# Sixteen runs of 64 KB with 4096 unread bytes after each, in place of one contiguous block of weights

**Profiler page.** The page is one execution under the profiler, slowest core; times in us unless marked ns, Lnnn a source line. Parts: engine busy times, 40 slices in busy tenths (PEclk is TensorE's granted clock), DMA queues, the critical chain, the costliest instruction groups (busy, mean ns, idle before and its releaser), DMA issues.

```text
span 1140.5 us, 12534 instructions; the slowest of 8 cores (1127.9 to 1140.5 us)
## 1 busy us (share of the span) xinstructions
PE 886.0 (78%) x5014; PEld 432.9 (38%) x5014; DVE 190.6 (17%) x391; ACT 183.8 (16%) x365; POOL 132.2 (12%) x339
## 2 busy tenths in 40 slices
PE   4458888998999998989997767666666666666665
PEld 0016766555666654555642222221122212211222
DVE  0002333222222312223221103000000000000003
ACT  0002332312222212222221001100000000000002
POOL 3110240202101001010112000211011101110110
PEclk9978999999899999999999999999999999999999
DMA  9999999999999999999999999999999999999995
GB/s 264 330 331 332 336 320 335 328 337 329 329 337 328 336 336 334 334 337 333 334 339 331 330 332 329 331 332 340 334 336 333 334 334 330 336 338 334 314 336 207
DMA packets 55985, 373.85 MB, mean 328 GB/s; under 512 B 6738, under 2 KB 8446, under 8 KB 12792
## 3 DMA queue, kind: packets, MB, share of 16 engines
q1 hardware_dynamic: 54408, 369.95, 97.1%
q0 software_dynamic: 1088, 2.89, 1.0%
q10 hardware_dynamic: 432, 0.22, 0.1%
HBM read 371.19 MB, written 1.84 MB: 327 GB/s over the span
## 4 chain that ended last, share of the span: by engine, by line
DMA 78%; PE 18%; DVE 1%; ACT 1%; issue 1%; SPq 0%; ACTq 0%; DVEq 0%
DMA raw<-in_w 78%; PE bank L1395 17%; DVE w_lo L1127 1%; PE bank L1554 1%; ACT w_hi L935 1%; PE bank L1401 0%; DVE r L1127 0%; ACT row_buf L935 0%; SPq L703 0%; SPq L697 0%; ACT probs L1081 0%; PE bank L1646 0%; ACT k_swap L935 0%; DVE va L1127 0%; DVE rstd L1127 0%
## 5 line engine op out<-in xcount | busy, mean ns | idle before, releaser
L1395 PE MATMUL bank<-raw,rows 128*64 128x512 f32 x1152 | 280.4, 607 | 93.0 <-DMA raw<-in_w 92.9
L1395 PE MATMUL bank<-u_lo,w_hi 128*128 128x266 f32 x512 | 155.0, 303 | 24.0 <-DVE w_lo L1127 20.9
L1395 PEld LDWEIGHTS bank<-raw,rows 128*64 128x64 f32 x1152 | 72.0, 136 | 251.2 <-DMA raw<-in_w 114.8
L1395 PE MATMUL bank<-raw,c_silu_of 128*32 128x512 f32 x768 | 128.8, 684 | 44.3 <-DMA raw<-in_w 41.4
L1395 PE MATMUL bank<-u_hi,w_lo 128*128 128x266 f32 x512 | 149.6, 292 | 0.0
L1395 PE MATMUL bank<-u_hi,w_hi 128*128 128x266 f32 x512 | 149.5, 292 | 0.0
L1395 PEld LDWEIGHTS bank<-u_lo,w_hi 128*128 128x128 f32 x512 | 100.0, 195 | 65.2 <-issue 55.2
L935 ACT ACTIVATE row_buf<-bank 128x512 f32<-128x512 f32 (+1 forms) x77 | 45.2, 588 | 486.5 <-PE bank L1395 486.5
L1395 PE MATMUL bank<-raw,hidden 128*64 128x512 f32 x352 | 85.9, 604 | 43.8 <-DMA raw<-in_w 43.8
L1127 DVE TENSOR_TENSOR w_lo<-raw,w_hi 128x1024 fp32r<-128x1024 f32 x64 | 79.0, 1238 | 180.7 <-ACT w_hi L935 180.7
L1183 DVE TENSOR_REDUCE added<-bank 128x168 f32<-128x336 f32 x41 | 20.7, 505 | 488.7 <-PE bank L1554 488.6
(11 more groups left out here) (269 smaller groups left out, 523.3 us busy)
## 6 DMA issues: line engine op xcount, KB each, us to landing
raw<-in_w SPq DMA_DIRECT2D x336, 1024.0 KB, 12.5
raw<-in_w SPq DMA_DIRECT2D x24, 512.0 KB, 10.9
x<-in_x SPq DMA_DIRECT2D x1, 2128.0 KB, 24.9
consts<-in_consts SPq DMA_DIRECT2D x1, 656.0 KB, 11.7
state<-in_state POOLq DMA_DIRECT2D x1, 512.0 KB, 13.6
out_ret_prompt<-state_p SPq DMA_DIRECT2D x1, 512.0 KB, 9.2
out_ret_sample<-state SPq DMA_DIRECT2D x1, 512.0 KB, 9.5
out_kv_new<-kv_own SPq DMA_DIRECT2D x1, 336.0 KB, 5.9
```

Of the source, the lines that this page charges most:

```text
L1395: return nc.tensor.matmul(out, lhsT, rhs, start=start, stop=stop, skip_group_check=True)
```

**Old kernel.**

| | before |
|---|---|
| time, median of three runs | 1144.31 us (1140.28 to 1145.63) |
| the profiled execution, its own time | 1142.3 us |
| span of its slowest core (core 7) | 1140.5 us |
| spans of the eight cores | 1127.9 to 1140.5 us |
| median of cores 0 to 3, of cores 4 to 7 | 1130.8 us, 1137.2 us |
| busy share: PE, DVE, ACT, POOL | 78%, 17%, 16%, 12% |
| bytes moved by the core's 16 DMA engines | 373.85 MB, mean 328 GB/s |
| granted TensorE clock, mean of core 7 | 0.979 |

**Reference program.**

```python
mod = silu(cond) @ w_ada + b_ada                     # 2048 -> 6*2048
u = x * (1 + sc1) + sh1
qa, ka, va, fa, qr, kr, vr, gr, ga, gb = split(u @ w_in)
oa = forgetting_attention(qa, ka, va, logf, past)
ob = groupnorm(retention(rope(qr), rope(kr), vr, state)) * silu(gr)
merged = sigmoid(ga) * (oa @ w_pa) + sigmoid(gb) * (ob @ w_pb)
x = LN(ALPHA * x + g1 * (merged @ w_o))
u2 = x * (1 + sc2) + sh2
a, b = split(u2 @ w_up)                              # 2048 -> 2*5632
h = gelu(causal_dwconv3(a)) * b
x = LN(ALPHA * x + g2 * (h @ w_down))
```

**Patch.** The blocks of `ada`, `q`, `g`, `pa`, `pb`, `a` and `b` are laid out anew in memory. Eight rows (16384 elements, 64 KB) are followed by 1024 elements (4096 bytes) that no load reads, so that a block spans 16 x 68 KB = 1088 KB. Up to 16 blocks of one matrix, next to each other in that matrix, are packed behind one another, at the place of the first of them to be used; the memory order is thus no longer the order of use in every place. The blocks of the tiles, of `o` and of `down` keep their form. One load still brings one block of 1 MB, to the same buffer, in the same order and under the same waits; its source now has three dimensions, 16 x 8 x 2048 (before: 128 x 2048).

```diff
+RUN, GAP = P // 16 * CW, 1024
+STRETCH = P * CW // RUN * (RUN + GAP)
+BATCH = 16
...
+def batch_of(unit):
+    kind, index, first = unit
+    pairs = CHUNKS_OF.get(kind, 8) // 2
+    count = pairs * GROUPS_OF[kind]
+    begin = (pairs * index + first) // BATCH * BATCH
+    return pairs, begin, min(BATCH, count - begin)
...
+def with_gaps(kind, pairs, begin, count):
+    blocks = -(-count * STRETCH // (P * CW))
+    at = np.arange(blocks * P * CW, dtype=np.int32).reshape(blocks, P, CW)
+    no = begin + np.minimum(at // STRETCH, count - 1)
+    run, inside = at % STRETCH // (RUN + GAP), np.minimum(at % (RUN + GAP), RUN - 1)
+    inside += RUN * run
...
+def places():
+    units, at, blocks = [], {}, 0
+    for m, u in enumerate(UNIT_KEYS):
+        if u[0] in TILES + KMAJOR:
+            units.append(layout(u))
+            at[m] = blocks, None
+            blocks += 1
+        elif m not in at:
+            pairs, begin, count = batch_of(u)
+            units.append(with_gaps(u[0], pairs, begin, count))
+            for n in range(count):
+                group, pair = (begin + n) // pairs, (begin + n) % pairs
+                at[UNIT_AT[u[0], group, pair]] = blocks, n * STRETCH
+            blocks += units[-1][3]
+    return units, at
...
                 for to, unit, row in LOADS[m]:
-                    if row is None:
-                        sp.dma_start(raw[SLOT[m]][:], a["w"][unit, :, :]).then_inc(landed[SLOT[m]], 16)
+                    block, ahead = PLACE[unit]
+                    if ahead is not None:
+                        run = flat_w[block * P * CW + ahead:block * P * CW + ahead + STRETCH
+                                     ].rearrange("(e w) -> e w", w=RUN + GAP)[:, 0:RUN]
+                        if RUN > CW:
+                            run = run.rearrange("e (r c) -> e r c", c=CW)
+                        sp.dma_start(raw[SLOT[m]][:], run).then_inc(landed[SLOT[m]], 16)
+                    elif row is None:
+                        sp.dma_start(raw[SLOT[m]][:], a["w"][block, :, :]).then_inc(landed[SLOT[m]], 16)
                     else:
-                        half = a["w"][unit, row:row + HALF, :].rearrange("q (r c) -> (q r) c", r=2)
+                        half = a["w"][block, row:row + HALF, :].rearrange("q (r c) -> (q r) c", r=2)
```

More of the change, by code:

```diff
@@ L115, in weave @@
     return units + [whole("down", NFF - 1)]
+GROUPS_OF = {"ada": 24, "qr": 2, "qa": 2, "gr": 2, "ga": 4, "gb": 4, "pa": 4, "pb": 4, "a": NFF, "b": NFF}
 CHUNKS_OF = {"pa": 4, "pb": 4}
@@ L163, in layout @@
     return (kind, (head, 0, at, CH * c + col % CH), 0, 1)
-UNITS = [layout(u) for u in UNIT_KEYS]
+def batch_of(unit):
[10 more added lines that the diff above has]
+    inside += RUN * run
+    index = [n.astype(np.int16) for n in (no // pairs, no % pairs, inside // CW, inside % CW)]
+    return (kind, tuple(index), 0, blocks)
+def places():
[13 more added lines that the diff above has]
+    return units, at
+UNITS, PLACE = places()
 MOVED = ("c", "u_rows", "ln_c", "oa", "ob", "merged", "u2", "hidden")
@@ L684, in build @@
         block = ctx.enter_context(nc.Block())
+        flat_w = a["w"].rearrange("u p c -> (u p c)")
         @block.sync
```

**Outcome.** Slower: a run takes 37.5% more time than it did.

| | before | after |
|---|---|---|
| time, median of five runs | 1144.15 us | 1572.49 us (1565.35 to 1581.9) |
| ratio, with its 95% interval | | 1.3753 (1.3699 to 1.3806) |
| the profiled execution, its own time | 1142.3 us | 1578.0 us |
| span of its slowest core | 1140.5 us | 1576.2 us (core 5) |
| packets, bytes, mean rate | 55985, 373.85 MB, 328 GB/s | 55985, 373.85 MB, 237 GB/s |

A forecast was written before the change was run, and what follows sets the result against it. The prediction took the weight stream to bound the kernel, at 3.13 us per 1 MB block. A third of a per cent of rate on 801 us of stream gave 1144.3 - 3 = 1141 us, range 1108 to 1153 us.

The forecast's parts named there:

- The weight stream bounds the kernel, at 3.13 us a block: Weight loads: the chain of waits lies on them for 78% of the span; one 1 MB block per 3.13 us.
- The reading that TensorE was busy for 96 to 98 of 100 us all the way from 200 to 600 us: From 200 to 600 us, TensorE was taken as able to follow a stream only 2 to 4% faster.
- The same packets: Weight loads: order, buffers, waits and 8 KB rows stay, so the same packets were expected, with no byte added or removed.
- A conflict in memory at starts 64 KB apart, which the gap might remove: Reads of 256 blocks: engines might hinder each other at equal power-of-two offsets; removal worth 2 to 4%; over 0.5% faster: 0.38.
- The half that took the even rate for a ceiling which the place of the reads doesn't set: Weight stream: the even 329 to 335 GB/s looked like a ceiling independent of read places, held likelier by a little.
- The forecast gain of 3 us: Stream time of the 256 blocks: mixing conflict and ceiling, a third of a per cent of rate, 801 x 0.0035 = 3 us.
- The way to a slower kernel: The 256 blocks: worse descriptors or uneven places cost 2%, 16 us, giving 1160 us; slower by over 0.5%: 0.20.

**Why the prediction was wrong.**

**The main cause.** The change wrote the source of 256 of the 348 weight loads as 16 x 8 x 2048 in place of 128 x 2048. That shape, and not the gaps, made a block take about 4.9 us of the weight stream in place of 3.13, and the kernel 1572.49 us in place of 1144.15. With the shape alone, on dense blocks in the old order, the kernel took 1580.38 us, against 1144.97 for the kernel before beside it. With gaps and the packing but a source of two dimensions it took 1141.42 us against 1144.97 (ratio 0.9977, 0.9954 to 0.9999). With gaps and three dimensions, but 32 items of four rows outermost, it took 1148.61 us against 1142.34 (ratio 1.0038, 0.9997 to 1.0079).

**How the shape acts.** The median packet of 8 KB took 309 ns before and 578 ns after, with an upper quartile of 618, twice 309; the mean rose from 392 to 544. Sixteen engines with 618 ns for each 8192 bytes would move 212 GB/s, an estimate that meets the 213 GB/s of a changed block. In two kernels that read the same 64 rows with 16 items outermost, a load of 512 KB landed after 10.0 us when it wrote partitions 0 to 63, and after 6.5 us when it wrote partitions 32 to 95. So in that pair the loss is on the side of the on-chip memory, and hangs on which partitions are written; 16 items outermost, of four rows, read at nearly the old rate when they went to partitions 32 to 95. That the changed kernel loses in the same way is inferred. No row of the trace names the partitions of a DMA engine; that a source of 16 items of eight rows hands each engine eight neighbouring partitions, and one of 32 or 128 does not, fits these times and is not shown by them.

The Trainium skill, SBUF — State Buffer, section "Door 1: The DMA port swizzle", has 16 ports for DMA, chosen by bits 2 to 4 and bit 6 of the partition's number, so that partitions 32 apart in one half of 64 share a port. By that, partitions 0 to 63 reach 8 ports and 32 to 95 all 16; the pair of 64-row kernels agrees in which is faster, with 2.6 and 1.7 us for a half block, though the factor is 1.5 and not 2. The second was near the whole stream's rate already: 512 KB in 1.7 us are 308 GB/s, and the kernel before read at 335. The Trainium skill, DMA: Bandwidth & Descriptors, section "The descriptor swizzle", gives an engine, in a transfer to 128 partitions, four partitions and the four that lie 32 further on, each engine its own port. Worked out from the two maps, eight neighbours would instead lie on two ports, the same two as those of the engine four further on, and both engines would write them in the same order. The upper quartile of 618 ns, twice 309, agrees with that; no run here reads out the assignment.

**Step by step.**

- *The weight stream bounds the kernel, at 3.13 us a block.* Right, and the reason why the loss came through nearly whole: 256 blocks x 1.77 us more are 453 us, and 428 were measured. TensorE's matmuls had 18% of the chain that ended last before the change and 4% after, so part of the new stream time probably fell where TensorE had set the pace; no run sizes that. The reading that TensorE was busy for 96 to 98 of 100 us all the way from 200 to 600 us was a little high: from 400 to 500 us it was busy for 93.
- *The same packets.* Right by count and size (55985, 373.85 MB), and it was the step that misled. "The order, the buffers and the waits stay, and a row is still 8 KB, so I expect the same packets": from equal packets the prediction took equal service. It treated the new source as a matter of where bytes lie in memory, and put at nothing that its shape could change how fast the same packets are served. This is the step that failed. In its place the runs showed packets of the same size with a median of 578 ns and not 309, and a block at about 4.9 us and not 3.13; with the shape alone the median packet took 579 ns and the kernel 1580.38 us.
- *A conflict in memory at starts 64 KB apart, which the gap might remove.* None to speak of: gaps that let the eight-row stretches start 68 KB apart were worth 0.01 to 0.46% with a source of two dimensions. The half that took the even rate for a ceiling which the place of the reads doesn't set was borne out. The forecast gain of 3 us stood on 0.35% of rate that no row gave; that the kernel with gaps and a source of two dimensions came out 3.6 us below the one before is no support for it, but luck. The Trainium skill, DMA: Bandwidth & Descriptors, section "Latency and other measured facts", tells of copies whose rate fell from 207 GB/s at a row pitch of 512 KiB to 103 at 4 MiB, and came back when 4 KiB were added to the pitch of 4 MiB. No run here has such a pitch: the rows lie 8 KB apart and the eight-row stretches 64 KB.
- *The way to a slower kernel: "the three-dimensional source is cut into descriptors less well", 2% or 16 us.* It named the right part of the change. The 2% had no row behind it and was mis-sized: a changed block took about 57% longer (4.9 against 3.13 us), and the kernel 428 us. Whether the cutting into descriptors is what loses isn't shown; the count and sizes of the packets stayed. The range ended at 1153 us, short even of the 1160 us that this case gave.

**What is a consequence.** TensorE's granted clock fell from a mean of 0.979 to 0.820, and the matmuls on weights from 607 to 719 ns. TensorE still stood idle for a third of the span and has 4% of the chain that ended last, so this probably costs little; no run changes the clock alone. That it follows from the slow loads is borne out by the others: with the shape alone the mean clock was 0.827, while the kernels whose loads kept the old rate had 0.978 and 0.973.

**What to carry to other kernels.**

When the access pattern of a load is rewritten, look at how its source is cut into items along the outermost dimension, and which partitions the load writes. Equal packets and bytes don't tell that the rate stays: to 128 partitions, 128 rows or 32 items of four ran at about 335 GB/s, and 16 items of eight at 213. The number 16 by itself is not the fault, as 16 items of four rows to partitions 32 to 95 ran at about 308. Before a pad in memory is judged, test the access pattern that it needs by itself, on data without the pad. The duration of the packets (a median of 309 against 578 ns) showed the loss within one profile.

**What the runs showed of the hardware.**

- A load of 128 rows of 8 KB with 16 items of eight outermost ran at about 213 GB/s, and one with 32 items of four at about 335 GB/s, the same as 128 x 2048.
- Loads of 64 rows with identical sources differed by their destination: about 2.6 us for 512 KB to partitions 0 to 63, and 1.7 us to partitions 32 to 95, a third less.
- In the stretches shown, DMA engines counted as busy for 0.96 to 1.00 of the time at 226 to 245 GB/s, and for 0.99 to 1.00 at 329 to 335 GB/s. The busy share told next to nothing of the rate.
